# Two experts at a time: gate and up weights in 4 KB pieces, six PSUM banks on one group of columns

## The chip, the cores and the metric

The kernel runs on one core of a Trainium2 chip. The metric is the device time of one launch in microseconds. Before the change it is 2012.51 us, the median of three runs (2008.27 to 2016.11).

## The reference

One inference step of a two-layer decoder trunk in float32 for 256 prompt rows and 64 sample rows, 320 rows in all. Each layer has a mixer and a channel mixer. Layer 0's channel mixer is a dense SwiGLU. Layer 1's is a mixture of eight experts with two chosen per row, and the change lies there alone:

```python
def _swiglu(h, w_gate, w_up, w_down):
    return (jax.nn.silu(h @ w_gate) * (h @ w_up)) @ w_down
...
    for e in range(N_EXPERTS):
        out = out + combine[..., e:e + 1] * _swiglu(h, w_gate[e], w_up[e], w_down[e])
```

Each expert has a gate and an up matrix of 1024 x 2816 and a down matrix of 2816 x 1024, 34.6 MB together. The rows that an expert gets are gathered, and its result is scaled and scattered back.

## The kernel before, in words

The expert part is a row of jobs. A job streams one expert's weights from HBM through a ring of seven slots in SBUF (`MRAW`, 8 KB per partition and slot) and multiplies them on TensorE. The work of a job is cut into 35 pairs (`PAIRS`): 24 pairs for gate and up (`GPAIRS`), 11 for down. A slot holds one pair of one expert, filled by two DMAs (gate and up, or two row blocks of down).

There are two kinds of expert work. A *half* job has at most 64 rows and multiplies the raw float32 weights (`XEF2`, `PS[..., half_, ...]`, line 2922). A *split* job has up to 128 rows and multiplies a high part and a low part of the weights: ScalarE copies raw weights to a rounded high part (`both_hi_part`, line 1939), VectorE subtracts to get the low part (`both_lo_part`, line 1294), and TensorE runs three products (lines 2932, 2933 and 2939; 2962, 2963 and 2970 for down).

The jobs run in this order: one narrow job (0); `ONE` (a single expert whose rows take both the split and the half path from the same weights); `TWO` and `THREE`, each with two experts side by side, one half and one split (`stride == 2`); narrow job 6; and the extra jobs, of which these inputs have one. The narrow jobs (line 2988, 3006) load gate and up as one row block by 1024 (or 768) columns, in pieces of 4 KB (3 KB).

In `ONE`, `TWO` and `THREE` the 2816 columns are walked in six tiles: two of 512, two of 512, two of 384 (`cols_at`). A pair is two row blocks of 128 by one tile's 512 (384) columns, so four pairs finish a tile and a piece of a DMA is 2 KB (1.5 KB). Tile t uses three PSUM banks (gate, up, half result), and tiles take the two sets `EVEN_BANKS` and `ODD_BANKS` in turn. When a tile is finished (`p % 4 == 3`), ScalarE takes silu of the gate bank (line 1997) and copies the half bank (1998), and VectorE multiplies with the up bank (1527). The finished tile is later turned by TensorE (`turn`, `turn2`, line 2790) at pairs 4t+5 and 4t+6; down needs it turned. The first set (`banks[0]`) is also the accumulator of down.

Order is set by each engine's instruction stream and by semaphores. `load_two` on SyncE (lines 631 to 653) issues slot by slot: slot q of `TWO` or `THREE` is pair q // 2 of the half expert (q even) or the split expert (q odd), and its issue waits until slot q - 7 is free. A half slot is free when its half products are done (`m_used`); a split slot when its low part is made (`m_lo`). ScalarE at step p of `both_act` does first the finished tile's silu and copy, then the turned tiles' work, then the high part of pair p + 2; VectorE at step p does the product, the side work, then the low part of pair p + 2. So the high and the low part of pair p + 1 stand ahead of the work of a tile that finishes in pair p, and that of pair p + 2 behind it. At the last pair ScalarE scales the result out of the down banks (`YEH`, 2001 and 2003), VectorE makes the low parts (`YEL`, 1534 and 1536) and signals `y_made`. Beside its pairs TensorE does side work at fixed pairs: eight `combine`s of the job before (pairs 2 to 9), turns, places, picks, and the gathering fills for the next job at 24, 25, 28 and 30.

Of the kernel before, what the change touches and what calls it, by code (L numbers as in the profile page):

```python
# [20 lines left out]
F32 = mybir.dt.float32  # L21
# [4 lines left out]
ALU = mybir.AluOpType  # L26
# [3 lines left out]
P = 128  # L30
D = 1024
KD = D // P
# [30 lines left out]
def side_units(turns, others, start=0):  # L63
# [8 lines left out]
    for p in range(PAIRS):  # L72
# [13 lines left out]
SIDE_TWO, J_TWO = side_units([4 * t + 5 for t in range(TURNS)],  # L86
                             COMBINES + TURNS_BOTH + PLACES_BOTH + [(15, "pick2", 0), (19, "pick", 0)], J_ONE)
SIDE_THREE, J_THREE = side_units([4 * t + 5 for t in range(TURNS)],
                                 COMBINES + TURNS_BOTH + PLACES_BOTH + [(19, "pick", 0)], J_TWO)
# [16 lines left out]
class Both:  # L106
# [9 lines left out]
    half_next: bool  # L116

# [185 lines left out]
def build(nc, a, out):  # L303
    ctx = ExitStack()
    with ctx:
# [161 lines left out]
        SG2 = at("sg2", [P, 512], F32, O_H1 + 19968)  # L467
# [80 lines left out]
        def _(sp):  # L548
# [128 lines left out]
        def _(dve):  # L677
# [841 lines left out]
            def both_dve(both, then=None):  # L1519
# [3 lines left out]
                for p in range(PAIRS):  # L1523
                    if p < GPAIRS and p % 4 == 3:
# [106 lines left out]
        def _(act):  # L1631
# [357 lines left out]
            def both_act(both, then=None):  # L1989
# [3 lines left out]
                for p in range(PAIRS):  # L1993
                    if p < GPAIRS and p % 4 == 3:
# [3 lines left out]
                        A.activation(SG2[:, 0:w], PS[:, half_, 0:w], ACT.Copy).then_inc(copied2, 1)  # L1998
# [192 lines left out]
        def _(pe):  # L2191
# [643 lines left out]
            def side_both(both, p, before, then):  # L2835

                job, order = both.job, both.order
                for s, what, k in both.side[p]:
# [8 lines left out]
                    elif what == "turn2":  # L2847
                        pe.wait_ge(copied2, order * TURNS + (k + 1))
                        ins = turn(bank, SG2, tile_at(k)[1])
# [46 lines left out]
            def both_pe(both, before, then):  # L2896
# [44 lines left out]

                def down_both(p):
# [30 lines left out]
                for p in range(PAIRS):  # L2973
                    ins = gate_up_both(p) if p < GPAIRS else down_both(p)
                    ins.then_inc(m_used, 1)
                    side_both(both, p, before, then)
# [97 lines left out]
```

## Time and profile before

| | |
|---|---|
| Median of three runs | 2012.51 us |
| The profiled execution's own time | 2011.32 us |
| Its span | 2009.5 us |
| TensorE (PE) busy | 1913.1 us, 95% |
| VectorE (DVE) busy | 958.0 us, 48% |
| ScalarE (ACT) busy | 739.3 us, 37% |
| DMA queue of the weights | 458.02 MB, 65.2% of 16 engines' span |
| `TWO`, from its first to its last product | 1458.7 to 1637.2 us |
| `THREE` | 1637.2 to 1814.6 us |
| Narrow job 6 and the extra job | 1814.6 to 1992.4 us |

The profile comes from one execution, 1.2 us below the median. Busy shares are averages over stages with different limits, so a stage is read by its own stretch of the timeline: whether TensorE has idle time there, and at what rate the transfers run.

### The profile page before, as it was taken

The numbers are of one execution on the slowest core, as the hardware profiler recorded it, in microseconds if no ns is written. First come the engines' busy times: TensorE is split into PE (matmuls) and PEld (weight loads), VectorE is DVE, ScalarE is ACT, GpSimd is POOL, SyncE is SP. The second block draws the span as 40 slices with busy tenths as digits, with TensorE's granted clock in tenths as the row PEclk, the third lists the DMA queues.
The fourth block names the chain that finished last, engine by engine and source line by source line (L and its number), as shares of the span: only waits on it lengthen the run. The fifth ranks groups of instructions, "written<-read, shape, count | busy, mean of one in ns | idle before, by whom it ended". The sixth has DMA issues, their size and how long they took to land. (4 is left out here: it accounts for less than half of the span.)

```text
span 2009.5 us, 30899 instructions
## 1 busy us (share of the span) xinstructions
PE 1913.1 (95%) x12597; PEld 1474.3 (73%) x12597; DVE 958.0 (48%) x1320; ACT 739.3 (37%) x925; POOL 127.2 (6%) x169
## 2 busy tenths in 40 slices
PE   7999999998999989999999989899999999999797
PEld 5999899897999979998998963356556655653233
DVE  4477454456444354675545551255455455542011
ACT  4433334345334344343243431244444444441001
POOL 2200002300000003000023010000000000000000
PEclk9999999999999999999999999999999999999999
DMA  9635356573665637343566559957699999999995
GB/s 352 207 116 163 106 164 183 178 264 93 200 202 189 216 97 219 116 121 120 164 181 190 186 185 370 398 179 240 203 366 355 400 396 387 378 409 407 400 406 217
DMA packets 263678, 488.53 MB, mean 243 GB/s; under 512 B 16919, under 2 KB 161417, under 8 KB 263538
## 3 DMA queue, kind: packets, MB, share of 16 engines
q1 hardware_dynamic: 254080, 458.02, 65.2%
q0 software_dynamic: 9440, 28.50, 4.7%
q8 instruction: 100, 1.64, 0.3%
q14 instruction: 40, 0.33, 0.1%
q10 hardware_dynamic: 18, 0.04, 0.0%
HBM read 473.90 MB, written 12.59 MB: 242 GB/s over the span
## 5 line engine op out<-in xcount | busy, mean ns | idle before, releaser
L689 DVE TENSOR_TENSOR wlo<-raw,whi 128x1024 fp32r<-128x1024 f32 x244 | 289.1, 1212 | 312.9 <-ACT whi L1645 311.8
L2287 PE MATMUL ps<-h1h,whi 128*128 128x320 f32 x1248 | 385.6, 321 | 7.6 <-DVE h1l L796 3.9
L2288 PE MATMUL ps<-h1l,whi 128*128 128x320 f32 x1248 | 370.9, 309 | 0.0
L1294 DVE TENSOR_TENSOR mhi<-mraw,mhi 128x2048 fp32r<-128x2048 f32 (+1 forms) x105 | 227.8, 2169 | 187.7 <-ACT mhi L1939 172.8
L1645 ACT ACTIVATE whi<-raw 128x1024 fp32r<-128x1024 f32 x244 | 247.7, 1046 | 118.1 <-PE ps L2672 44.8
L2287 PEld LDWEIGHTS ps<-h1h,whi 128*128 128x128 f32 x1248 | 235.7, 189 | 24.2 <-issue 17.7
L1939 ACT ACTIVATE mhi<-mraw 128x2048 fp32r<-128x2048 f32 (+1 forms) x105 | 189.6, 1814 | 148.8 <-DMA mraw<-in_w_exp_up 72.8
L2288 PEld LDWEIGHTS ps<-h1l,whi 128*128 128x128 f32 x1248 | 235.8, 189 | 0.0
L2333 PE MATMUL ps<-h1h,wlo 128*128 128x320 f32 x1248 | 209.3, 310 | 0.0
L2333 PEld LDWEIGHTS ps<-h1h,wlo 128*128 128x128 f32 x1248 | 189.0, 188 | 0.4 <-issue 0.4
L2988 PE MATMUL ps<-mraw,xef 128*64 128x512 f32 (+1 forms) x576 | 125.6, 567 | 17.4 <-DMA mraw<-in_w_exp_up 15.2
L2922 PE MATMUL ps<-mraw,xef 128*64 128x512 f32 (+1 forms) x576 | 129.2, 569 | 1.7 <-DVE yel L1573 1.7
L2932 PE MATMUL ps<-mhi,xeh 128*128 128x512 f32 (+1 forms) x288 | 115.6, 401 | 0.1
L2933 PE MATMUL ps<-mhi,xel 128*128 128x512 f32 (+1 forms) x288 | 107.8, 374 | 0.0
L2932 PEld LDWEIGHTS ps<-mhi,xeh 128*128 128x128 f32 x288 | 53.9, 187 | 60.0 <-issue 44.6
L2988 PEld LDWEIGHTS ps<-mraw,xef 128*64 128x64 f32 x576 | 37.4, 136 | 81.6 <-issue 47.1
L3006 PE MATMUL ps<-mraw,gtf 128*64 128x512 f32 x264 | 64.7, 617 | 13.0 <-DMA mraw<-in_w_exp_down 12.3
L2287 PE MATMUL ps<-h2h,whi 128*128 128x320 f32 x256 | 77.0, 315 | 0.0
L2288 PE MATMUL ps<-h2l,whi 128*128 128x320 f32 x256 | 75.5, 309 | 0.0
L2922 PEld LDWEIGHTS ps<-mraw,xef 128*64 128x64 f32 x576 | 35.0, 136 | 52.3 <-issue 52.2
L2939 PE MATMUL ps<-mhi,xeh 128*128 128x512 f32 (+1 forms) x288 | 72.6, 373 | 0.6 <-DVE mhi L1294 0.6
L1493 DVE TENSOR_TENSOR gtf<-sgt,ps 128x256 f32<-128x256 f32 (+1 forms) x36 | 14.3, 398 | 112.4 <-ACT sgt L1985 112.4
(472 smaller groups left out, 2835.7 us busy)
## 6 DMA issues: line engine op xcount, KB each, us to landing
mraw<-in_w_exp_down SPq DMA_DIRECT2D x176, 512.0 KB, 12.2
raw<-in_w_in SPq DMA_DIRECT2D x128, 512.0 KB, 4.0
mraw<-in_w_exp_gate SPq DMA_DIRECT2D x128, 512.0 KB, 8.8
mraw<-in_w_exp_up SPq DMA_DIRECT2D x128, 512.0 KB, 11.4
raw<-in_w_ada SPq DMA_DIRECT2D x64, 512.0 KB, 3.8
mraw<-in_w_exp_gate SPq DMA_DIRECT2D x64, 384.0 KB, 6.3
mraw<-in_w_exp_up SPq DMA_DIRECT2D x64, 384.0 KB, 9.5
pause<-in_w_ada SPq DMA_DIRECT2D x32, 512.0 KB, 6.6
```

What stands on the lines that cost most here:

```text
L689: V.tensor_tensor(WLO[:, u % RAW_UNITS, 0:w], RAW[:, u % RAW_UNITS, 0:w], WHI[:, h % HI_UNITS, 0:w].bitcast(F32), ALU.subtract).then_inc(l ...
L1294: V.tensor_tensor(MHI[:, BOTH_HI + n % BOTH_LO, 0:w], MRAW[:, both.pair(n) % RAW_RING, 0:w], MHI[:, n % BOTH_HI, 0:w].bitcast(F32), ALU.su ...
L1645: A.activation(WHI[:, h % HI_UNITS, 0:w], RAW[:, u % RAW_UNITS, 0:w], ACT.Copy).then_inc(hi_made, 1)
L1939: A.activation(MHI[:, n % BOTH_HI, 0:w], MRAW[:, pair % RAW_RING, 0:w], ACT.Copy).then_inc(m_hi, 1)
L2287: M.matmul(out_, w, v[0], start=start, stop=False, skip_group_check=True)
L2288: M.matmul(out_, w, v[1], start=False, stop=False, skip_group_check=True)
L2333: ins = M.matmul(PS[:, 2 * j + m, 0:T], w[1][:, s], parts[0][:, k * T:(k + 1) * T], start=False, stop=(k == KD - 1), skip_group_check=True)
L2922: ins = M.matmul(PS[HALF * j:HALF * j + HALF, half_, 0:w], XEF2[:, k, :], raw_[:, (2 * j + n) * w:(2 * j + n + 1) * w], start=(k == 0), st ...
L2932: M.matmul(PS[:, bank, 0:w], XEH[:, k, :], hi_[:, s], start=(k == 0), stop=False)
L2933: M.matmul(PS[:, bank, 0:w], XEL[:, k, :], hi_[:, s], start=False, stop=False)
L2939: ins = M.matmul(PS[:, bank, 0:w], XEH[:, k, :], lo_[:, s], start=False, stop=(k == KD - 1))
L2988: ins = M.matmul(PS[HALF * j:HALF * j + HALF, GROUP_BANKS[g][2 * i], 0:w], XEF[:, k, :], MRAW[:, p % RAW_RING, s], start=(k == 0), stop=(k ...
```

## The change

In `TWO` and `THREE` (`ONE` stays as it was) a pair of gate and up is one row block of 128 by 1024 (768) columns, both tiles of a group at once; eight pairs finish a group. The six banks hold the two tiles of one group, three banks each. All of a group's silus, copies and products come at its eighth pair. The turns move to pairs 9, 11, 17, 19, 25 and 27 (`turn2` one pair later each). `SG2` gets a second buffer.

```diff
+TURN_GROUPED = [8 * (t // 2) + 9 + 2 * (t % 2) for t in range(TURNS)]
+TURNS_GROUPED = [(p + 1, "turn2", t) for t, p in enumerate(TURN_GROUPED)]
...
-                            (c0, w), k = cols_at(n // 4), 2 * (n % 4)
+                            (c0, w), k = GROUPS[n // KD], n % KD
                             rows = (wg, wu)[j][bass.ds(e, 1)].rearrange("e (k p) n -> p (e k) n", p=P)
-                            sp.dma_start(MRAW[:, slot, 2 * w * j:2 * w * (j + 1)].rearrange("p (k n) -> p k n", k=2),
-                                         rows[:, k:k + 2, c0:c0 + w]).then_inc(m_raw[slot], 16)
+                            sp.dma_start(MRAW[:, slot, 2 * w * j:2 * w * (j + 1)].unsqueeze(1),
+                                         rows[:, k:k + 1, c0:c0 + 2 * w]).then_inc(m_raw[slot], 16)
...
+                    if both.grouped() and p < GPAIRS and p % KD == KD - 1:
+                        w = GROUPS[p // KD][1]
+                        for i in range(2):
+                            dve.wait_ge(gate_out, both.tile(2 * (p // KD) + i))
+                            V.tensor_tensor(SG[:, i, 0:w], SG[:, i, 0:w], PS[:, both.banks[i][1], 0:w], ALU.mult)\
+                                .then_inc(prod_made, both.stride)
...
+                    if both.grouped() and p < GPAIRS and p % KD == KD - 1:
+                        w = GROUPS[p // KD][1]
+                        act.wait_ge(m_used, both.used(p) - 1)
+                        for i in range(2):
+                            A.activation(SG2[i][:, 0:w], PS[:, both.banks[i][2], 0:w], ACT.Copy).then_inc(copied2, 1)
+                        act.wait_ge(m_used, both.used(p))
+                        for i in range(2):
+                            A.activation(SG[:, i, 0:w], PS[:, both.banks[i][0], 0:w], ACT.Silu).then_inc(gate_out, both.stride)
...
+                def gate_up_grouped(p):
+                    g, k, w = p // KD, p % KD, GROUPS[p // KD][1]
...
+                    def half_products(i):
+                        if p == 0 and i == 1:
+                            pe.wait_ge(y_made, job + 1)
+                        if k == 0 and g:
+                            pe.wait_ge(copied2, order * TURNS + (2 * g + i - 1))
...
+                    def high_products(i):
+                        if k == 0 and g:
+                            pe.wait_ge(prod_made, both.tile(2 * g + i - 2))
...
+                    half_products(0)
+                    if p == 0:
+                        pe.wait_ge(m_hi, order * PAIRS + 1)
+                        high_products(0)
+                        pe.wait_ge(m_lo, order * PAIRS + 1)
+                        low_products(0)
+                        half_products(1).then_inc(m_used, 1)
+                        high_products(1)
+                        return low_products(1)
+                    half_products(1).then_inc(m_used, 1)
+                    pe.wait_ge(m_hi, order * PAIRS + (p + 1))
+                    for i in range(2):
+                        high_products(i)
+                    pe.wait_ge(m_lo, order * PAIRS + (p + 1))
+                    for i in range(2):
+                        ins = low_products(i)
+                    return ins
```

The wait on `y_made` stood at pair 4 of `TWO` and `THREE` before (`if p == (0 if before is None else 4)`). In the diff the block with `gate_out` waits is VectorE's, the one with `m_used` waits is ScalarE's, and `gate_up_grouped` is TensorE's. `down_both` is not edited; at its first row block it waits, ahead of the half products, for `copied2` of the fifth tile and for `prod_made` of the fifth tile (index 4).

## Rows read from the trace of the kernel before

**Rows 1.** Busy time by stretch: start:end, length, engines' busy us, clock, DMA share, GB/s.

```profile
1458.60:1637.20 178.60, 177.19 (x811) 106.41 (x810) 94.81 (x82) 74.94 (x66) 1.89 (x2) 1.00 1.02 379
1637.20:1814.60 177.40, 176.49 (x797) 104.43 (x796) 92.08 (x74) 77.03 (x65) 0.95 (x1) 1.00 1.04 391
...
1862.60:1990.00 127.40, 107.51 (x500) 38.15 (x501) 9.64 (x25) 10.03 (x23) 0.00 (x0) 0.99 0.97 381
```

**Rows 2.** The same view, shorter stretches with one kind of piece each.

```profile
1535.00:1550.00 15.00, 15.00 (x76) 9.65 (x74) 8.21 (x12) 7.88 (x8) 0.95 (x1) 1.00 0.91 308
1550.00:1570.00 20.00, 20.00 (x115) 14.38 (x114) 9.71 (x14) 7.94 (x9) 0.95 (x1) 1.00 1.05 376
1580.00:1620.00 40.00, 38.60 (x168) 21.78 (x167) 19.46 (x12) 17.34 (x16) 0.00 (x0) 1.00 1.03 409
1655.00:1714.00 59.00, 59.00 (x262) 35.14 (x259) 33.03 (x28) 25.72 (x22) 0.00 (x0) 1.00 1.05 387
1937.00:1951.00 14.00, 12.87 (x69) 4.67 (x65) 1.73 (x7) 1.58 (x3) 0.00 (x0) 1.00 1.03 402
```

**Rows 3.** Timeline, first pair of TWO: start, length, engine, line [idle before <-releaser].

```profile
1458.67 1.94 PE L2922 MATMUL ps<-mraw,xef 128*64 128x512 f32 x8
1458.78 0.69 ACT L2001 ACTIVATE yeh<-ps,sw 128x512 fp32r<-128x512 f32 x1 [2.88 <-PE ps L2970]
1458.85 2.29 DVE L1294 TENSOR_TENSOR mhi<-mraw,mhi 128x2048 fp32r<-128x2048 f32 x1 [7.41 <-PE ps L2970]
...
1462.38 0.74 DVE L1536 SCALAR_TENSOR_TENSOR yel<-ps,sw,yeh 128x512 fp32r<-128x512 f32 x1
...
1463.53 1.94 PE L2922 MATMUL ps<-mraw,xef 128*64 128x512 f32 x8
```

**Rows 4.** Timeline, pair 24 (the first of down) of TWO.

```profile
1574.27 0.49 PE L2790 MATMUL ps<-cf,sg 128*128 128x128 f32 x3
1578.44 1.94 PE L2953 MATMUL ps<-mraw,gtf 128*64 128x512 f32 x8
1579.17 1.91 ACT L1939 ACTIVATE mhi<-mraw 128x2048 fp32r<-128x2048 f32 x1 [3.42 <-DMA mraw<-in_w_exp_down]
1580.99 0.47 ACT L1997 ACTIVATE sg<-ps 128x384 f32<-128x384 f32 x1
1581.11 2.29 DVE L1294 TENSOR_TENSOR mhi<-mraw,mhi 128x2048 fp32r<-128x2048 f32 x1 [3.52 <-ACT mhi L1939]
1583.32 0.55 DVE L1527 TENSOR_TENSOR sg<-sg,ps 128x384 f32<-128x384 f32 x1
1584.51 0.60 PE L2732 MATMUL ps<-cf,xg 128*128 128x128 f32 x4
```

**Rows 5.** Timeline, pairs 0, 1 and 3 of THREE on TensorE, pair 0's high part.

```profile
1637.22 1.94 PE L2922 MATMUL ps<-mraw,xef 128*64 128x512 f32 x8
1637.22 1.91 ACT L1939 ACTIVATE mhi<-mraw 128x2048 fp32r<-128x2048 f32 x1 [3.51 <-DMA mraw<-in_w_exp_up]
1642.64 1.94 PE L2922 MATMUL ps<-mraw,xef 128*64 128x512 f32 x8
1654.25 1.94 PE L2922 MATMUL ps<-mraw,xef 128*64 128x512 f32 x8
```

**Rows 6.** Timeline, pair 24 of THREE.

```profile
1758.08 1.91 ACT L1939 ACTIVATE mhi<-mraw 128x2048 fp32r<-128x2048 f32 x1 [3.28 <-DMA mraw<-in_w_exp_down]
1758.12 1.94 PE L2953 MATMUL ps<-mraw,gtf 128*64 128x512 f32 x8
```

**Rows 7.** Timeline: TWO's pair 18, high part and TensorE's start (pair 18 of 384 columns).

```profile
1548.73 1.49 ACT L1939 ACTIVATE mhi<-mraw 128x1536 fp32r<-128x1536 f32 x1 [0.23 <-DMA mraw<-in_w_exp_up]
1554.33 1.51 PE L2922 MATMUL ps<-mraw,xef 128*64 128x384 f32 x8
```

**Rows 8.** Timeline, first product of narrow job 6, and its first idle time on data.

```profile
1814.64 1.08 PE L2988 MATMUL ps<-mraw,xef 128*64 128x512 f32 x4
...
1864.70 1.51 PE L2988 MATMUL ps<-mraw,xef 128*64 128x384 f32 x8 [0.57 <-DMA mraw<-in_w_exp_up]
```

More of the change, by code:

```diff
@@ L85 @@
                              COMBINES + TURNS_BOTH + PLACES_BOTH + [(15, "pick2", 0), (19, "pick", 0)], J_FIRST)
[L86 to L89, printed above, removed]
+TURN_GROUPED = [8 * (t // 2) + 9 + 2 * (t % 2) for t in range(TURNS)]
+TURNS_GROUPED = [(p + 1, "turn2", t) for t, p in enumerate(TURN_GROUPED)]
+SIDE_TWO, J_TWO = side_units(TURN_GROUPED,
+                             COMBINES + TURNS_GROUPED + PLACES_BOTH + [(15, "pick2", 0), (19, "pick", 0)], J_ONE)
+SIDE_THREE, J_THREE = side_units(TURN_GROUPED,
+                                 COMBINES + TURNS_GROUPED + PLACES_BOTH + [(19, "pick", 0)], J_TWO)
 assert JAUX % 2 == 0 and J_THREE == 5 * JAUX
@@ L116, with grouped @@
     half_next: bool
+    def grouped(self):
+        return self.stride == 2
     def used(self, p):
@@ L466, in build @@
         PM2 = at("pm2", [P, TT, P], F32R, O_H1 + 18432)
-        SG2 = at("sg2", [P, 512], F32, O_H1 + 19968)
+        SG2 = [at(f"sg2_{i}", [P, 512], F32, O_H1 + (19968, 16384)[i]) for i in range(2)]
         XG2 = at("xg2", [P, D], F32, O_H1 + 8192)
@@ L1523, in both_dve @@
                 for p in range(PAIRS):
-                    if p < GPAIRS and p % 4 == 3:
+                    if both.grouped() and p < GPAIRS and p % KD == KD - 1:
[4 more added lines that the diff above has]
+                                .then_inc(prod_made, both.stride)
+                    if not both.grouped() and p < GPAIRS and p % 4 == 3:
                         t, w = p // 4, cols_at(p // 4)[1]
@@ L2848, in side_both @@
                         pe.wait_ge(copied2, order * TURNS + (k + 1))
-                        ins = turn(bank, SG2, tile_at(k)[1])
+                        ins = turn(bank, SG2[k % 2 if both.grouped() else 0], tile_at(k)[1])
                     elif what == "place":
@@ L2940, in gate_up_both, with low_products @@
                     return ins
+                def gate_up_grouped(p):
+                    g, k, w = p // KD, p % KD, GROUPS[p // KD][1]
+                    hi_, lo_ = MHI[:, p % BOTH_HI, :], MHI[:, BOTH_HI + p % BOTH_LO, :]
+                    raw_ = half_ready(p)
+                    def half_products(i):
[3 more added lines that the diff above has]
+                            pe.wait_ge(copied2, order * TURNS + (2 * g + i - 1))
+                        for j in range(2):
+                            ins = M.matmul(PS[HALF * j:HALF * j + HALF, both.banks[i][2], 0:w], XEF2[:, k, :],
+                                           raw_[:, (2 * j + i) * w:(2 * j + i + 1) * w], start=(k == 0), stop=(k == KD - 1),
+                                           skip_group_check=True)
+                        return ins
+                    def high_products(i):
+                        if k == 0 and g:
+                            pe.wait_ge(prod_made, both.tile(2 * g + i - 2))
+                        for j in range(2):
+                            o_, s = PS[:, both.banks[i][j], 0:w], slice((2 * j + i) * w, (2 * j + i + 1) * w)
+                            M.matmul(o_, XEH[:, k, :], hi_[:, s], start=(k == 0), stop=False)
+                            M.matmul(o_, XEL[:, k, :], hi_[:, s], start=False, stop=False)
+                    def low_products(i):
+                        for j in range(2):
+                            s = slice((2 * j + i) * w, (2 * j + i + 1) * w)
+                            ins = M.matmul(PS[:, both.banks[i][j], 0:w], XEH[:, k, :], lo_[:, s], start=False, stop=(k == KD - 1))
+                        return ins
+                    half_products(0)
[14 more added lines that the diff above has]
+                        ins = low_products(i)
+                    return ins
@@ L2973, in both_pe @@
                 for p in range(PAIRS):
-                    ins = gate_up_both(p) if p < GPAIRS else down_both(p)
+                    if p >= GPAIRS:
+                        ins = down_both(p)
+                    else:
+                        ins = gate_up_grouped(p) if both.grouped() else gate_up_both(p)
                     ins.then_inc(m_used, 1)
```

4 lines of the change are left out of this document (2 added, 2 removed).

## The prediction

> **What bounds the kernel now.** I read the busy time by stretch first. In `TWO` and `THREE` TensorE is busy 177.2 of 178.6 us and 176.5 of 177.4 us, while the 16 DMA engines are full as well, at 379 and 391 GB/s; after 1862.6 TensorE idles 20 of 127 us and the transfers alone set the pace [rows 1]. So both engines are nearly the bound in the changed stretch, and which one matters must be read pair by pair.
>
> The transfers move 376 GB/s in 1.5 KB pieces, 387 in 2 KB, 402 in 3 KB and 409 in 4 KB [rows 2]. From 1535 to 1550 they fall to 308 GB/s at a share of 0.91 while TensorE has no idle time: there the queue waits for free slots, and TensorE is the bound [rows 2]. From 1550 on they are full, 1.4 us of TensorE's time is lost between 1580 and 1620 [rows 2], and the high part of pair 24 starts only when its data land [rows 4]. `THREE` begins late on data as well [rows 5]. From there the transfers run full to the end; TensorE first idles for data again at 1864.7, in narrow job 6 [rows 8].
>
> So I keep two delays against the kernel before: L, how much later TensorE is, and S, how much later the stream of weights is. The end follows S, because the last 127 us wait for data [rows 1, 8]. L counts where it moves S through the ring of seven slots.
>
> **Pieces.** A pair of two experts is 2.10 MB at 512 columns and 1.57 MB at 384. At 387 and 376 GB/s they take 5.42 and 4.18 us; at 409 and 402 they take 5.13 and 3.91 us, so 0.29 and 0.27 us are saved per pair [rows 2]. In `THREE` that is 16 x 0.29 + 8 x 0.27 = 6.8 us. In `TWO` the saving up to 1550 is worth nothing, because the slots bound the transfers there; the 20 us after it shrink by 20 x (1 - 376/402) = 1.3 us. The whole of it is 8.1 us, and it is real only where the transfers don't wait for slots.
>
> The Trainium skill, DMA: Bandwidth & Descriptors, section Specifications, puts the smallest transfer for line rate at 512 B, so by it 2 KB and 4 KB pieces should run alike; the 387 against 409 GB/s disagree, and the measurement decides. It is the third rival below.
>
> **Start of TWO.** Pair 0 now needs both bank sets. The second set holds the down result of the job before, and `y_made` comes 1462.38 + 0.74 - 1458.67 = 4.45 us after TensorE has finished that job [rows 3]. A pair takes 1463.53 - 1458.67 = 4.86 us [rows 3]; before, its wait for `y_made` stood at pair 4 and cost nothing. Now half of pair 0 (2.43 us) comes before the wait and half behind it: 4.45 + 0.05 + 2.43 = 6.93 us, L = +2.1. Nothing else waits behind it but slot 0's release. Until pair 16 TensorE never idles, so L stays +2.1, and as the ring bounds the transfers around 1545, S = +2.1 there too.
>
> **Group ends at pairs 8 and 16.** The next group overwrites the banks just finished. ScalarE copies both half banks while the high products run, then needs 0.1 + 0.6 us for the first silu and VectorE 0.1 + 0.7 us for its product (at 384 columns 0.47 and 0.55 [rows 4]; a third more at 512), 1.5 us in all. TensorE has 1.94 us of half products to do first [rows 3], and side work of 0.7 us at pairs 7 and 15. I take 0. It holds only if ScalarE and VectorE are free, that is if the next pair's data landed some 4 us before the group's end; otherwise see the second rival. Bounds: 0 to 3 us for each of four.
>
> **Pair 24.** The same happens at the first down pair, but its waits stand ahead of its half products, so nothing hides them. And the order on ScalarE and VectorE is: high part of 24, silus, then low part of 24, products. In `TWO` the data of pair 24 landed at 1579.17, after TensorE had begun the pair (1578.44), and the silu ran behind the 1.91 us copy, the product behind the 2.29 us subtraction [rows 4]. Before, nobody waited for that product. Now: TensorE gets there 2.1 us later and 0.8 us earlier, as two turns (0.4 each, [rows 4]) go behind pair 24: 1579.7. The data land at 1579.17 + 2.1 - 1.3 = 1580.0. Then 1.91 + 2.29 + 0.55 gives 1584.8 for the start of pair 24, L = +6.4 there. Down itself took 1637.22 - 1578.44 = 58.8 us [rows 4, 5]; its work is 11 x 4.86 + four fills (0.5 net of the 0.60 busy, [rows 4]) + two turns = 56.3 us, so 2.5 us were waits for data. These go, because TensorE is now later than the data, and two turns are added: 57.1 us. End of `TWO` at 1641.9, L = +4.7. Bounds of the new wait: 1.3 us (data early: silu and product alone) to 6.5.
>
> **Start of THREE.** From pair 0 to pair 3 took 17.03 us before [rows 5]; pair 0's 5.42 us holds 0.56 us of waiting for data. After: 6.93 (as in `TWO`) + 4.86 + 4.86 + 0.73 for the combine = 17.4 us, the waits for data gone. L = +5.1. The combine's 0.73 is what 17.03 leaves when three pairs at 5.42 are taken off, within 0.1. Until pair 23 TensorE is busy throughout (59.00 of 59.00 us [rows 2]) and keeps L = +5.1.
>
> **The stream in THREE.** S comes in at 2.1 - 1.3 = +0.8 and falls by 0.29 us a pair while TensorE stays 5 us late: the data soon run into the ring's limit. Seven slots are 3.5 pairs; where the ring was the bound before, pair 18's data came 1554.33 - 1548.73 = 5.6 us before TensorE wanted them [rows 7]. Before, that lead in `THREE` was 0 at both ends ([rows 5]: high part and pair start together; [rows 6]: 1758.08 and 1758.12). So after the first pairs S follows L less the lead gained. From pair 20 on the transfers of down take 5.13 us a pair against 4 us of TensorE's 384-column pairs, which uses the lead up again, as before. Net of it I estimate a gain of 2.4 us in lead: S = 5.1 - 2.4 = +2.7 at pair 24. Bounds: a gain of 8 (ring never felt) to 0, S = -3 to +5.
>
> Pair 24: TensorE is there at 1758.12 + 5.1 - 0.8 = 1762.4 [rows 6], data at 1760.8; the silu waits for the copy's end at 1762.7, then 2.29 + 0.55 give 1765.6, L = +7.5. Down took 1814.64 - 1758.12 = 56.5 us [rows 6, 8], of which 11 x 4.86 + 2 x 0.5 + 0.8 = 55.3 is work; with two more turns 56.1. L = +7.1 at the end.
>
> **Narrow jobs.** L is 4.4 us beyond S. TensorE was ahead of its data from 1864.7 on [rows 8], so it catches up; but for some pairs the ring now holds back the transfers, which I put at 1.3 us (bounds 0 and 4.4). S at the end = +4.0.
>
> **Sum.** 2011.3 (the profiled execution's own time) + 4.0 = 2015.3; the median of the runs is 1.2 above that execution, so 2016.5.
>
> **Rivals.**
> 1. The transfers' gain arrives whole. For it: the stream is full from 1550 to the end and the end waits for it [rows 1, 2]. Against: TensorE is busy just as fully, and gets 13 us of new waits. S = -8.1: 2012.5 - 8.1 = 2004.4. It decides where the ring is never felt in `THREE`, that is if the lead can grow to 13 us.
> 2. Slower: silu and product queue behind the next pair's high and low part at pairs 8 and 16 too. Price: 1.91 + 2.29 + 0.7 + 0.7 less the 1.94 of half products and 0.7 of side work, 3 us, at four group ends: 12 us, nearly all passed on, 2016.5 + 11 = 2027.5. Point: the next pair's data land less than 2 us before the group's last product. Before, leads in `THREE` were 0 to 4 us; against it speaks that the new wait at the start gives TensorE 5 us more of lead.
> 3. Pieces don't set the rate (the rule above): S doesn't fall by 1.3 in `TWO`, nor by 0.8 on `THREE`'s last loads: 2.1 us more, 2018.6.
> 4. New waits only use time that was lost to data before (2.5 + 1.7 + 1.2 us) and the ring passes none of the rest on: 2012.5.
>
> **Numbers.** Forecast 0.45, rival 1 0.20, rival 2 0.15, rival 3 0.07, rival 4 0.13. A measurement of this kernel tells 0.5% (10 us) from no change. Rival 1 lies 8 us below, so I give it 0.08 of faster, and 0.02 come from elsewhere: 0.10. Slower: rival 2 whole but 0.02, and 0.07 of the tails of the forecast and rival 3: 0.20. Within: 0.70. The forecast's own range is 2012 to 2022; with rival 1 below and most of rival 2 above, 2004 to 2027.
>
> **What would show it.** The stretch of `THREE`'s 512-column pairs at about 395 to 409 GB/s instead of 387; TensorE idle some 2 us in pair 0 of both steps, on VectorE's `yel`; idle 3 to 5 us ahead of the first down product (line 2953 before), on VectorE's `sg` product; no idle time at pairs 8 and 16; first product of narrow job 6 some 7 us later relative to the start of `TWO`, and TensorE's next wait for data later than 1864.7. It would be wrong if that first product comes less than 4 us later, if the transfers show 409 GB/s with share 1.0 all through `THREE` (rival 1), or if TensorE idles over 1 us at pairs 8 and 16 (rival 2).

## The result and the profile after

The changed kernel takes 2020.59 us (median of 8 runs, 2015.18 to 2022.31), the kernel before 2013.2 us in the same set (8 runs, 2008.27 to 2016.11). The ratio is 1.0035, 95% interval 1.0021 to 1.0048. The same kernel, timed again in a later set, took 2017.83 us, ratio 1.0022 (1.0007 to 1.0037). So the change costs 4 to 7 us, 0.2 to 0.35%. The forecast of 2016.5 us, 4.0 above the kernel before, has the right sign and its range holds the result; the amount was put 3 us too low against the first set and by 0.4 us against the second.

The profiled execution took 2015.18 us, the lowest of its eight. Its `TWO` begins at 1455.61 instead of 1458.67, 3.1 us early, and the edit touches nothing ahead of `TWO`. I therefore count from the first product of `TWO`. To the first product of narrow job 6 it is 363.89 us, 355.97 before [rows 3, 8]: +7.9. To the end of the span it is 557.8 us, 550.8 before: +7.0. The repeat's profile gives +7.7 and +4.3. Two kernels were profiled twice (this one and `a_all2`): the distance to job 6 repeats within 0.3 us, that from job 6 to the end within 2.5 us.

The busy time by stretch after the change, in the columns of [rows 1]: `TWO`, `THREE`; then parts of `THREE` and the stretches at pair 24 of either step.

```profile
1455.60:1638.20 182.60, 177.41 (x811) 107.30 (x810) 95.14 (x82) 76.88 (x67) 3.02 (x2) 0.99 0.98 377
1638.20:1819.40 181.20, 176.03 (x797) 105.20 (x796) 93.01 (x74) 73.82 (x64) 0.94 (x1) 0.99 1.00 385
...
1656.00:1715.00 59.00, 59.00 (x263) 35.10 (x262) 31.65 (x27) 24.43 (x20) 0.00 (x0) 1.00 1.01 386
1643.60:1680.00 36.40, 36.40 (x156) 20.85 (x154) 18.63 (x15) 13.40 (x7) 0.00 (x0) 1.00 1.01 398
1718.00:1738.00 20.00, 19.81 (x99) 12.72 (x96) 10.45 (x12) 8.49 (x9) 0.00 (x0) 1.00 0.93 322
...
1580.40:1583.00 2.60, 2.60 (x8) 0.56 (x8) 0.71 (x2) 1.91 (x1) 0.00 (x0) 0.68 1.02 408
1583.00:1585.00 2.00, 2.00 (x7) 1.59 (x6) 1.77 (x1) 0.00 (x0) 0.00 (x0) 0.56 1.04 414
1762.50:1766.00 3.50, 3.46 (x9) 0.91 (x9) 1.61 (x2) 1.91 (x1) 0.00 (x0) 0.55 1.03 411
```

Against [rows 1] the two steps are 4.0 and 3.8 us longer with nearly the same busy time on TensorE: it now idles 5.2 us in each, 1.4 and 0.9 before. `THREE`'s 512-column stretch, where nothing idles, moves 386 GB/s, and 387 before [rows 2]. Only the share fell, from 1.05 to 1.01. The 4 KB pieces did run faster, 398 GB/s at first, but then the ring was full and the transfers waited, down to 322 GB/s at a share of 0.93. The last three lines show something I had not foreseen: after the wait at pair 24 TensorE's granted clock is 0.55 to 0.68, which is its level of 1.2 GHz with a part at 2.4.

The DMA queue's own waits in `TWO` and `THREE` (total, number and longest, in us) say the same. This is its wait, ahead of a load of gate and up, for a slot that TensorE still reads, first in the kernel before and then in the changed one:

```profile
SPq L645 <- PE ps L2922: 90.1, 36, 4.1
```

```profile
SPq L652 <- PE ps L2976: 131.5, 42, 6.5
```

TensorE's waits from 1450 to 1900 of the changed kernel, as total, number and longest:

```profile
PE ps L3082 <- DMA mraw<-in_w_exp_down: 7.9, 5, 6.0
PE ps L3026 <- DVE sg L1535: 7.0, 2, 3.6
PE ps L2976 <- DVE yel L1549: 2.5, 2, 1.2
...
PE ps L2987 <- DVE sg L1535: 0.2, 1, 0.2
```

The second and third lines are the new waits: 7.0 us in two for VectorE's product ahead of the first down product (line 3026, 2953 before), and 2.5 us for `yel` in pair 0. The group ends at pairs 8 and 16 (line 2987) cost 0.2 us. The timeline of the changed kernel (start, length, engine, line) shows pair 0 of `TWO`, pair 24 of `TWO`, pair 24 of `THREE`, TensorE's first long wait for data, and its first one for data of the extra job's gate and up:

```profile
1455.61 1.08 PE L2976 MATMUL ps<-mraw,xef 128*64 128x512 f32 x4
...
1459.31 0.74 DVE L1549 SCALAR_TENSOR_TENSOR yel<-ps,sw,yeh 128x512 fp32r<-128x512 f32 x1
...
1460.11 1.08 PE L2976 MATMUL ps<-mraw,xef 128*64 128x512 f32 x4 [1.25 <-DVE yel L1549]
...
1462.70 1.94 PE L2976 MATMUL ps<-mraw,xef 128*64 128x512 f32 x8
...
1575.42 1.92 ACT L1952 ACTIVATE mhi<-mraw 128x2048 fp32r<-128x2048 f32 x1 [3.63 <-DMA mraw<-in_w_exp_down]
...
1575.90 0.86 PE L2994 MATMUL ps<-mhi,xeh 128*128 128x384 f32 x4
...
1577.24 0.85 ACT L2011 ACTIVATE sg<-ps 128x384 f32<-128x384 f32 x2
...
1577.37 2.29 DVE L1301 TENSOR_TENSOR mhi<-mraw,mhi 128x2048 fp32r<-128x2048 f32 x1 [3.79 <-ACT mhi L1952]
1577.98 0.87 ACT L2014 ACTIVATE sg<-ps 128x384 f32<-128x384 f32 x2
...
1579.58 1.01 DVE L1535 TENSOR_TENSOR sg<-sg,ps 128x384 f32<-128x384 f32 x2
...
1580.38 2.77 PE L3026 MATMUL ps<-mraw,gtf 128*64 128x512 f32 x8 [3.62 <-DVE sg L1535]
...
1587.26 1.94 PE L3026 MATMUL ps<-mraw,gtf 128*64 128x512 f32 x8
...
1757.58 1.92 ACT L1952 ACTIVATE mhi<-mraw 128x2048 fp32r<-128x2048 f32 x1 [3.60 <-DMA mraw<-in_w_exp_down]
...
1762.55 3.47 PE L3026 MATMUL ps<-mraw,gtf 128*64 128x512 f32 x8 [3.41 <-DVE sg L1535]
...
1768.89 1.94 PE L3026 MATMUL ps<-mraw,gtf 128*64 128x512 f32 x8
...
1878.85 1.97 PE L3082 MATMUL ps<-mraw,gtf 128*64 128x512 f32 x4 [5.99 <-DMA mraw<-in_w_exp_down]
...
1907.50 1.08 PE L3064 MATMUL ps<-mraw,xef 128*64 128x512 f32 x4 [0.63 <-DMA mraw<-in_w_exp_up]
```

Read it at pair 24 of `TWO`: TensorE's last product of pair 23 ends at 1576.76. ScalarE is in the copy of pair 24 until 1577.34, then copies the two half banks (line 2011) and takes the two silus (line 2014), until 1578.85. VectorE spends 2.29 us on the low part of pair 24, until 1579.66, before it turns to the product, so the low part ends last; TensorE starts at 1580.38. Eight products that take 1.94 us at 2.4 GHz then take 2.77 us, and 3.47 in `THREE`. The pair took 6.88 us in `TWO` and 6.34 in `THREE`; without the slow clock 5.4 (it has a fill in it) and 4.86.

### The profile page after: what moved, and what is told of

Same layout as the page of the kernel before. It is cut to its first block and busy times, and to the rows that moved or that the text cites. A ratio compares the mean times of both kernels' runs of the same rounds, so it can differ in the third digit from the quotient of the medians.

```text
span 2013.4 us, 30891 instructions
## 1 busy us (share of the span) xinstructions
PE 1914.8 (95%) x12597; PEld 1477.1 (73%) x12597; DVE 959.2 (48%) x1320; ACT 738.2 (37%) x925; POOL 128.0 (6%) x169
## 5 line engine op out<-in xcount | busy, mean ns | idle before, releaser
L3064 PE MATMUL ps<-mraw,xef 128*64 128x512 f32 (+1 forms) x576 | 124.7, 566 | 11.7 <-DMA mraw<-in_w_exp_up 8.9
L3064 PEld LDWEIGHTS ps<-mraw,xef 128*64 128x64 f32 x576 | 37.8, 136 | 74.6 <-issue 48.4
L2976 PE MATMUL ps<-mraw,xef 128*64 128x512 f32 (+1 forms) x384 | 86.6, 570 | 2.5 <-DVE yel L1549 2.5
L3082 PE MATMUL ps<-mraw,gtf 128*64 128x512 f32 x264 | 65.9, 629 | 17.1 <-DMA mraw<-in_w_exp_down 16.5
L2987 PE MATMUL ps<-mhi,xeh 128*128 128x512 f32 (+1 forms) x192 | 77.2, 402 | 0.2 <-DVE sg L1535 0.2
L3026 PE MATMUL ps<-mraw,gtf 128*64 128x512 f32 x264 | 66.3, 624 | 7.0 <-DVE sg L1535 7.0
L2988 PE MATMUL ps<-mhi,xel 128*128 128x512 f32 (+1 forms) x192 | 71.8, 374 | 0.0
L2987 PEld LDWEIGHTS ps<-mhi,xeh 128*128 128x128 f32 x192 | 36.0, 187 | 41.5 <-issue 35.2
L2378 PE MATMUL ps<-whi,h1h 128*128 128x256 f32 x256 | 63.9, 287 | 0.0
```

The lines of the kernel that those rows point to most:

```text
L2976: ins = M.matmul(PS[HALF * j:HALF * j + HALF, both.banks[i][2], 0:w], XEF2[:, k, :], raw_[:, (2 * j + i) * w:(2 * j + i + 1) * w], start=( ...
L2987: M.matmul(o_, XEH[:, k, :], hi_[:, s], start=(k == 0), stop=False)
L2988: M.matmul(o_, XEL[:, k, :], hi_[:, s], start=False, stop=False)
L3026: ins = M.matmul(PS[HALF * h:HALF * h + HALF, down[2], :], GTF2[:, kf, :], raw_[:, (2 * (kf % 2) + h) * 512:(2 * (kf % 2) + h + 1) * 512], ...
L3064: ins = M.matmul(PS[HALF * j:HALF * j + HALF, GROUP_BANKS[g][2 * i], 0:w], XEF[:, k, :], MRAW[:, p % RAW_RING, s], start=(k == 0), stop=(k ...
```

## The experiments

The table gives, in us, three distances in each profiled execution and the timing against the kernel before in the same set. "Job 6" is the first product of narrow job 6. In b_start alone the first product of `TWO` itself comes behind a wait; its first distance counts that wait (4.53 us) in. In `a_24` and the three `a_all2` kernels the idle time stands one step later, ahead of the same pair's high products.

| kernel | first product of `TWO` to job 6 | job 6 to the end | idle ahead of first down product, `TWO` + `THREE` | median | ratio (95% interval) |
|---|---|---|---|---|---|
| before | 355.97 | 194.9 | 0 | | |
| after | 363.89 | 193.9 | 7.0 | 2020.59 | 1.0035 (1.0021 to 1.0048) |
| after_again | 363.71 | 191.4 | 8.5 | 2017.83 | 1.0022 (1.0007 to 1.0037) |
| b_start | 366.82 | 194.8 | 0 | 2021.09 | 1.0055 (1.0036 to 1.0074) |
| b_wait24 | 362.42 | 191.6 | 9.3 | 2016.43 | 1.0022 (1.0004 to 1.0039) |
| b_delay6 | 356.06 | 209.1 | 0 | 2024.19 | 1.0072 (1.0051 to 1.0094) |
| a_2kb | 368.80 | 191.4 | 9.2 | 2020.63 | 1.0044 (1.0027 to 1.0062) |
| a_order24 | 356.80 | 194.0 | 3.0 | 2012.85 | 1.0001 (0.9990 to 1.0012) |
| a_24 | 356.68 | 193.2 | 2.1 | 2011.72 | 0.9992 (0.9978 to 1.0005) |
| a_start2 | 363.76 | 191.2 | 8.3 | 2011.99 | 1.0005 (0.9989 to 1.0022) |
| a_all2 | 354.44 | 194.8 | 2.1 | 2007.94 | 0.9979 (0.9966 to 0.9992) |
| a_all2_2kb | 354.40 | 192.5 | 2.1 | 2009.91 | 0.9990 (0.9978 to 1.0002) |
| a_all2_again | 354.69 | 192.9 | 2.1 | 2009.13 | 0.9987 (0.9975 to 0.9999) |
| a_warm24 | 366.10 | 193.4 | see text | 2019.30 | 1.0032 (1.0016 to 1.0048) |

The timings of one kernel repeat to about 0.15%, so differences of 3 us between kernels are read from the first distance, and the timings settle only the larger ones.

### The two waits alone, on the kernel before

`b_start` moves the wait on `y_made` from pair 4 to pair 0:

```diff
-                    if p == (0 if before is None else 4):
+                    if p == 0:
                         pe.wait_ge(y_made, job + 1)
```

> The kernel before, with one line changed: TWO and THREE wait for y_made ahead of pair 0 instead of ahead of pair 4. Theory (TensorE's new waits, passed on to the weight stream through the ring): TensorE idles 4.5 us ahead of pair 0 of both; the stream waits for slots in TWO and is 4 to 5 us later from there; the whole time is 5 to 7 us longer, with TensorE some 7 us later at the end of THREE. Rival (a wait there only uses time that was lost to data before): under 2 us longer.

Timeline of b_start, pair 0 of `TWO` and of `THREE`:

```profile
1461.82 3.68 PE L2922 MATMUL ps<-mraw,xef 128*64 128x512 f32 x8 [4.53 <-DVE yel L1536]
...
1646.86 3.68 PE L2922 MATMUL ps<-mraw,xef 128*64 128x512 f32 x8 [6.32 <-DVE yel L1536]
```

TensorE idles 4.53 and 6.32 us, and the products after it take 3.68 us instead of 1.94. Counted from the end of the job before, job 6 is late by 10.9 us (366.82 - 355.97), the end of the span by 10.8 (4.53 + 557.1 - 550.8), and the timing says 0.55%, 11.1 us. So the wait reaches the end whole, as far as the 2.5 us tell by which the last stretch repeats; it speaks against the rival that the stream's slack takes it up. My expectation of 5 to 7 us was too low: it had `THREE`'s wait at 4.5 us where it was 6.32, and let the ring swallow a part. The wait costs more than in the changed kernel, where half of pair 0 stands ahead of it.

`b_wait24` makes the first down product wait for the last tile instead of the fifth:

```diff
-                            pe.wait_ge(copied2, order * TURNS + (TURNS - 1))
-                            pe.wait_ge(prod_made, both.tile(TURNS - 2))
+                            late = 1 if both.stride == 2 else 0
+                            pe.wait_ge(copied2, order * TURNS + (TURNS - 1 + late))
+                            pe.wait_ge(prod_made, both.tile(TURNS - 2 + late))
```

> The kernel before, with pair 24 of TWO and THREE waiting ahead of its half products for the copy and product of the last tile, as the changed kernel's has to. Theory: TensorE idles 4 to 5 us there because the product stands behind the low part of pair 24 on VectorE, and then runs 3.4 us at half clock; at the end of THREE it is 5 us later; the stream of weights takes on only what exceeds the slack of the ring, so the whole time is 0 to 2 us longer. Rival (a TensorE delay is passed on whole): 5 us longer. Rival (the product is there 1.3 us after the group's end): TensorE idles 1.3 us and nothing changes.

TensorE's waits in b_wait24, the line of the first down product:

```profile
PE ps L2954 <- DVE sg L1527: 9.3, 2, 5.1
```

Idle 5.1 and 4.2 us, job 6 late by 6.4 us, the end of the span by 3.2 (554.0 against 550.8), and the timing 0.22% up, 4.4 us (0.8 to 7.8). That lies between the theory (0 to 2 us) and the rival (5 us, passed on whole), nearer to the rival, and doesn't separate them. The wait at pair 24 alone, without the new pieces and groups, makes most of the 7.9 us of the change.

### How much of a delay the ring passes on

`b_delay6` adds 17 products that nobody reads ahead of pair 2 of narrow job 6 in the kernel before:

```diff
+                    if side is SIDE and before == "both" and p == 2:
+                        for _ in range(17):
+                            M.matmul(PS[:, 3, 0:512], ident, CF[:, 0:512], start=True, stop=True)
```

> The kernel before, with 17 matmuls of 512 columns that nobody reads ahead of pair 2 of narrow job 6: TensorE is 8 us later from there, the stream of weights not at all. It measures how much of a TensorE delay the ring passes on. Theory: slack of about 4 us, so the stream loses 4 us around narrow pairs 9 to 20 and the whole time is 3 to 5 us longer. Rival (no slack): 8 us longer. Rival (all hidden, since the last 120 us wait for data): under 1 us longer.

Timeline of b_delay6, the added products:

```profile
1817.88 14.86 PE L2998 MATMUL ps<-cf 128*128 128x512 f32 x34
```

Busy time of b_delay6 in the stretch in which they and the pairs after them run:

```profile
1822.00:1832.00 10.00, 10.00 (x25) 4.41 (x24) 0.00 (x0) 0.00 (x0) 0.00 (x0) 1.00 0.53 213
1832.00:1842.00 10.00, 10.00 (x42) 3.57 (x42) 1.46 (x3) 0.00 (x0) 0.00 (x0) 1.00 0.62 210
```

The added products took 14.86 us, about twice what I had sized. The end came 14.4 us later, measured from `TWO`'s first product (565.2 against 550.8), though the tail of this kernel waits for data [rows 1, 8]. The transfers fall to 210 GB/s at once. So 0.5 us of the delay was swallowed, give or take the 2.5 us by which the tail repeats. The timing, +0.72% or 14.5 us (10 to 19), points the same way. It speaks against a slack of 4 us, which would have left 11 us, but a small slack isn't excluded.

### What the pieces are worth

`a_2kb` keeps the changed kernel's order, with two pieces of 2 KB in place of one of 4 KB in the first two groups (the tiles of a group then lie 1024 columns apart, and the turns follow them):

```diff
-                            sp.dma_start(MRAW[:, slot, 2 * w * j:2 * w * (j + 1)].unsqueeze(1),
-                                         rows[:, k:k + 1, c0:c0 + 2 * w]).then_inc(m_raw[slot], 16)
+                                sp.dma_start(MRAW[:, slot, 2 * w * j:2 * w * (j + 1)].rearrange("p (i n) -> p i n", i=2),
+                                             rows[:, k, 0:2048].rearrange("p (i n) -> p i n", i=2)[:, :, c1:c1 + 512])
```

> The changed kernel with the order of work, waits and banks as they are, but the first two groups of TWO and THREE made of tiles that lie 1024 columns apart, so that their pieces are 2 KB again (the third group keeps 3 KB). Theory (in the changed kernel the ring bounds the stream in THREE, so the faster pieces buy little): 0 to 2 us longer than the changed kernel, 7 to 9 us longer than before; the stream at 387 GB/s in THREE's first pairs. Rival (the pieces' 4.6 us in THREE and 1.3 in TWO are won in full and only masked by the waits): 5 us longer than the changed kernel, 12 longer than before. Rival (2 KB and 4 KB run alike): no difference.

Busy time of a_2kb in `THREE`'s 512-column stretch, and its timeline at pair 24 of `THREE`:

```profile
1660.00:1719.00 59.00, 59.00 (x264) 34.89 (x262) 31.14 (x26) 24.45 (x19) 0.00 (x0) 1.00 1.05 385
```

```profile
1764.68 1.91 ACT L1963 ACTIVATE mhi<-mraw 128x2048 fp32r<-128x2048 f32 x1 [5.17 <-DMA mraw<-in_w_exp_down]
...
1769.63 3.56 PE L3037 MATMUL ps<-mraw,gtf 128*64 128x512 f32 x8 [5.37 <-DVE sg L1546]
```

With 2 KB the same stretch moves 385 GB/s, with 4 KB 386; only the share differs, 1.05 and 1.01. In these 59 us the pieces are worth nothing. Their gain comes at pair 24 of `THREE`, whose data land 2 us later with 2 KB, reckoned from TensorE's last product ahead of it, and so does the product behind the copy: idle 5.37 us instead of 3.41. At pair 24 of `TWO` the data are as early as with 4 KB (119.98 us after `TWO`'s first product, 119.81).

Job 6 is 4.9 us later than in the changed kernel, which is the price that the rival had set, but 2.0 us at most are the pieces'. The rest is the slow clock: pair 24 of `TWO` took 8.0 us instead of 6.88, and 1.6 us are a stretch at 1.2 GHz in `THREE`'s pair 0, after a wait that left the clock up in the changed kernel:

```profile
1646.36 1.75 PE L2987 MATMUL ps<-mraw,xef 128*64 128x512 f32 x4 [1.25 <-DVE yel L1560]
```

The timing can't separate the two kernels, 1.0044 and 1.0035.

### Moving the queue at pair 24

`a_order24` puts the high and the low part of pair 24 behind the silus and the products of the last group:

```diff
+                    if both.grouped() and p == GPAIRS - 1:
+                        both_lo_part(both, GPAIRS)
-                    if p + BOTH_LO < PAIRS:
+                    if p + BOTH_LO < PAIRS and not (both.grouped() and p + BOTH_LO == GPAIRS):
                         both_lo_part(both, p + BOTH_LO)
...
+                    if both.grouped() and p == GPAIRS - 1:
+                        both_hi_part(both, GPAIRS)
                     if p + 2 < PAIRS:
-                        both_hi_part(both, p + 2)
+                        if not (both.grouped() and p + 2 == GPAIRS):
+                            both_hi_part(both, p + 2)
```

> The changed kernel with one change of order: the high and the low part of pair 24 of TWO and THREE are made behind the silus and products of the last group instead of ahead of them. Theory (the product is late because it stands behind VectorE's low part of pair 24): TensorE's idle time ahead of the first down product falls from 3.6 and 3.4 us to 1.3 us, and the stretch at half clock after it goes; TensorE is some 7 us less late at the end of THREE less what then waits for data, so 4 to 6 us shorter than the changed kernel, 1 to 3 us longer than before. Rival (the late product was covered by late data anyway): idle time moves to the high products and nothing changes.

Timeline of a_order24, pair 24 of `TWO`:

```profile
1582.47 1.02 DVE L1535 TENSOR_TENSOR sg<-sg,ps 128x384 f32<-128x384 f32 x2 [3.80 <-ACT sg L2016]
...
1583.28 1.94 PE L3031 MATMUL ps<-mraw,gtf 128*64 128x512 f32 x8 [1.50 <-DVE sg L1535]
```

The idle time is 1.50 us in either step instead of 3.62 and 3.41, the eight products take 1.94 us again, and job 6 comes 7.1 us earlier than in the changed kernel. The idle time fell by 4.0 us; the slow clock's 1.5 us twice is the other 3. The timing is 1.0001, about 7 us less than the changed kernel's and a little more than the 4 to 6 expected: what is left of the change's cost, 0.8 us at job 6, the timing can't tell from nothing.

`a_24` adds to it that TensorE waits for `prod_made` behind the half products of pair 24, which don't read it:

```diff
-                            pe.wait_ge(prod_made, both.tile(TURNS - 2))
+                            if not both.grouped():
+                                pe.wait_ge(prod_made, both.tile(TURNS - 2))
...
+                    if both.grouped() and p == GPAIRS:
+                        pe.wait_ge(prod_made, both.tile(TURNS - 2))
                     pe.wait_ge(m_hi, order * PAIRS + (p + 1))
```

> The same, and in pair 24 the wait for the product stands behind the half products instead of ahead of them. Theory: no idle time of TensorE at pair 24, 1 to 2 us shorter again than with the order alone: between 1 us longer and 1 us shorter than before. Rival (the ring keeps the stream late from TWO's start on): still 4 us longer than before.

TensorE's waits in a_24 show why it brings only 0.1 us more at job 6:

```profile
PE ps L2981 <- DVE yel L1549: 2.5, 2, 1.2
PE ps L3043 <- ACT mhi L1954: 2.1, 2, 1.0
```

The wait for the product is gone, and 1.0 us in either step goes to the high part of pair 24, which had been put behind the silus. The wait changed its name from `sg` to `mhi`, where I had expected none.

### The start of a step

`a_start2` lets VectorE make `YEL` ahead of the next step's first low part, and TensorE do the half products of pair 1's first tile before the wait on `y_made`:

```diff
                     if p == PAIRS - 1:
-                        if then is not None:
-                            both_lo_part(then, 0, both)
                         for h in range(2):
...
+                        if then is not None:
+                            both_lo_part(then, 0, both)
...
                     if p == 0:
                         pe.wait_ge(m_hi, order * PAIRS + 1)
                         high_products(0)
-                        pe.wait_ge(m_lo, order * PAIRS + 1)
-                        low_products(0)
+                        gate_up_grouped(1, first_half=True)
                         half_products(1).then_inc(m_used, 1)
                         high_products(1)
+                        pe.wait_ge(m_lo, order * PAIRS + 1)
+                        low_products(0)
```

> The changed kernel with the start of TWO and THREE reordered: VectorE makes the low parts of the result (y_made) ahead of pair 0's low part, and TensorE does the first tile's half and high products of pair 0 and the first tile's half products of pair 1 before it waits for y_made; pair 24 as in the changed kernel. Theory: the 2.2 us lost at each start become about 0.2; 2 to 4 us shorter than the changed kernel, the rest being lost to data or to pair 24. Rival (the starts cost nothing, as data are late there anyway): the same time as the changed kernel.

TensorE's waits in a_start2:

```profile
PE ps L3030 <- DVE sg L1535: 8.3, 2, 4.4
...
PE ps L2976 <- DVE yel L1547: 0.6, 2, 0.3
```

The wait for `yel` falls from 2.5 to 0.6 us, and the one at pair 24 rises from 7.0 to 8.3. Job 6 comes at 363.76 us, as before the edit (363.89). The time saved at the start was waited away again at pair 24, where the data and the product set the time. The timing, 1.0005, would say that it helps by the 2 to 4 us expected, but no milestone of the profile moved (555.0 us to the end, 557.8 and 555.1 in the changed kernel's two profiles), and the repeats differ by 0.13%. I call this timing inconclusive.

`a_all2` joins the three edits, `a_all2_again` is the same kernel once more, and `a_all2_2kb` is `a_all2` with the 2 KB pieces of `a_2kb`.

> Both repairs of pair 24 and the reordered start together. Theory (the faster pieces are worth up to 8 us once TensorE is not made to wait, of which TensorE's own work leaves 5, the time that it lost to data before): 2 to 5 us shorter than the kernel before, with TensorE busy throughout TWO and THREE. Rival (the pieces gain nothing at all, since TensorE's work is the bound): the same time as before.

> The version with all three repairs once more, beside the changed kernel on one chip: 3 to 6 us shorter than the kernel before and 9 to 12 shorter than the changed one; TWO and THREE together 354.4 us. Rival: its first 0.2% below the kernel before was chance, and it lies within 0.1% of it.

> The version with both repairs of pair 24 and the reordered start, but with 2 KB pieces in the first two groups of TWO and THREE. It prices the pieces where TensorE doesn't wait for anything else. Theory (in that version the stream keeps ahead of TensorE only thanks to the faster pieces): TensorE waits for data again at the start of THREE and at pair 24, and TWO and THREE take 1.5 to 4 us longer together than with 4 KB pieces, about what the kernel before takes. Rival (the pieces are worth nothing, as TensorE's work is the bound): within 0.5 us.

Busy time of `TWO` and `THREE` in a_all2:

```profile
1459.60:1637.40 177.80, 176.30 (x811) 106.40 (x810) 94.61 (x82) 77.41 (x67) 3.02 (x2) 1.00 0.99 382
1637.40:1814.00 176.60, 174.91 (x797) 104.64 (x796) 92.91 (x74) 74.79 (x64) 0.94 (x1) 1.00 1.01 394
```

The same in a_all2_2kb:

```profile
1457.60:1635.40 177.80, 176.30 (x811) 106.40 (x810) 95.18 (x82) 77.53 (x67) 3.02 (x2) 1.00 1.01 381
1635.40:1812.00 176.60, 174.91 (x797) 104.65 (x796) 92.35 (x74) 74.36 (x64) 0.95 (x1) 1.00 1.04 395
```

With both waits mended the order of the change beats the kernel before: 2007.94 us, ratio 0.9979 (0.9966 to 0.9992), and 0.9987 (0.9975 to 0.9999) when repeated, 2.6 to 4.2 us. The second interval only just leaves out no change. TensorE still idles 1.5 and 1.7 us in the two steps, where I had expected it busy throughout. Now the start is worth something, 2.2 us at job 6 against `a_24` (354.44 and 356.68), since nothing later waits it away. 2 KB and 4 KB pieces in the first two groups give the same lengths and the same busy time of TensorE to 0.01 us, 354.40 and 354.44 us to job 6, against the theory that data would be waited for again. TensorE is the bound there, and the faster pieces only lower the share, 1.01 for 1.04 in `THREE`.

### Is it idle time that lowers the clock?

`a_warm24` gives TensorE products that nobody reads while it waits at pair 24:

```diff
                             pe.wait_ge(copied2, order * TURNS + (TURNS - 1))
+                            if both.grouped():
+                                s = slots_of(both.side, "turn")[TURNS - 2]
+                                pe.wait_ge(m_aux_out, AHEAD + s - 1)
+                                for _ in range(4):
+                                    M.matmul(PS[:, 4 + s % 2, 0:512], ident, CF[:, 0:512], start=True, stop=True)
                             pe.wait_ge(prod_made, both.tile(TURNS - 2))
```

> The changed kernel with four matmuls (0.87 us each, by the delay experiment) that nobody reads in TensorE's wait ahead of the first down product of TWO and THREE: the wait for the product is the same, TensorE is not idle in it. It tells the wait itself from the stretch at half clock behind it. Theory (the half clock follows the idle time and costs 1.5 us in pair 24 of each): no half clock there, pair 24 takes 5.4 us in TWO and 4.9 in THREE instead of 6.9 and 6.3, TensorE 2 to 3 us less late at the end of THREE, and 2 to 3 us shorter than the changed kernel. Rival (the clock falls whatever TensorE does there): no difference.

Timeline of a_warm24, the added products of `TWO` and of `THREE` and what follows in `THREE`:

```profile
1583.27 5.37 PE L3027 MATMUL ps<-cf 128*128 128x512 f32 x8 [2.05 <-issue]
...
1767.13 3.67 PE L3027 MATMUL ps<-cf 128*128 128x512 f32 x8 [1.44 <-issue]
...
1770.73 1.94 PE L3031 MATMUL ps<-mraw,gtf 128*64 128x512 f32 x8
...
1775.54 1.94 PE L3031 MATMUL ps<-mraw,gtf 128*64 128x512 f32 x8
```

In `THREE` they began after 1.44 us of idle time, the clock stayed at 2.4 GHz, and pair 24 took 4.81 us instead of 6.34. In `TWO` they began after 2.05 us, and the clock fell some 1 us after they had begun: they took 5.37 us instead of 3.67. The added products are longer than the wait they fill, so job 6 comes 2.2 us later than in the changed kernel and the timing, 1.0032, shows neither a gain nor the 2 to 3 us that I had expected.

> The changed kernel unaltered, to see how far the stretch from TWO's first product to the end repeats: 557.8 us in its first profile. Theory: within 2 us of it, of which most lies in the two narrow jobs, and TWO and THREE together 363.9 us within 1.

That run repeats the changed kernel, for the spread. Its idle time at pair 24 of `TWO` was 4.82 us where the first profile had 3.62, and job 6 came at 363.71 us against 363.89. Its timeline at pair 24 of `THREE`:

```profile
1769.18 1.94 PE L3026 MATMUL ps<-mraw,gtf 128*64 128x512 f32 x8 [3.65 <-DVE sg L1535]
```

The same wait as before, a little longer, and this time the clock stayed at 2.4 GHz: pair 24 took 4.81 us, as with the added products. So two executions of one kernel price the slow stretch, 6.34 less 4.81 or 1.5 us, and at the same time they take its proof from `a_warm24`: that the clock stayed up in its `THREE` need not be the added products' work. Whether filling a wait keeps the clock up stays open.

## Why the prediction was right, and where it was not

The steps in its own order, against the changed kernel's first profile.

- **What bounds.** Right in its main point, that L counts and the transfers' gain does not arrive. `a_all2_2kb` shows it sharply: pieces of half the size in the first two groups, no difference.
- **Pieces.** Rates of 398 to 414 GB/s were seen where the ring allowed. The gain in `THREE` was used up by waiting for slots within the first pairs, as the forecast said. Rival 1 (2004.4) fell. Rival 3, that the size doesn't set the rate, fell too: `a_2kb` needs a share of 1.05 for what 4 KB pieces move at 1.01, and its data at pair 24 of `THREE` are 2 us later. The Trainium skill, DMA: Bandwidth & Descriptors, section Specifications, puts the smallest transfer for line rate at 512 B; pieces of four and eight times that still differ here, 387 and 409 GB/s [rows 2], and the measurement decides.
- **Start of TWO.** Pair 0 took 7.09 us (1462.70 - 1455.61), 4.86 before: L = +2.2, forecast +2.1.
- **Group ends.** 0.2 us, forecast 0. Rival 2 (2027.5) fell: the half products cover silu and product as counted.
- **Pair 24 of TWO.** L = +5.0, forecast +6.4. Named cause and line were right: the product waits behind the next pair's copy and low part. The term that was off is S: I had put the data 0.8 us later than before, they came 0.7 us earlier (119.81 us after `TWO`'s first product, 120.50 before [rows 3, 4]). In the repeat they came at 121.04, 0.5 later than before, and L was +6.2: most of this miss is what two executions of one kernel differ by.
- **Down of TWO.** 57.9 us, forecast 57.1. The slow clock (1.5 us) more than explains the 0.8 us too many; L at the end of `TWO` is +4.1 (forecast +4.7).
- **THREE.** Pairs 0 to 3 took 17.56 us, forecast 17.4. At pair 24 TensorE's start is late by 7.5 us (forecast +7.5) and the data by 2.6 (forecast +2.7). L at the end is +7.9, forecast +7.1; the slow clock's 1.5 us more than cover the excess.
- **Narrow jobs.** The step that was mis-sized. I let the ring hold the transfers back by 1.3 us, so that 4.0 of L = +7.1 arrived and 3.1 were swallowed. TensorE's first wait for the extra job's gate and up came 88.95 us after job 6 before and 88.0 (87.3 in the repeat) after, so 7.0 and 6.1 of 7.9 and 7.7 us were still there: 0.9 to 1.6 swallowed. At the end it is +7.0 and +4.3 in the profiles and +7.1 and +4.4 us by the timings, on average 5.7. `b_delay6` and `b_start` point the same way with larger delays, 14.4 of 14.9 and 10.8 of 10.9 us arrived; `b_wait24` doesn't, with 3.2 of 6.4 in its profile. The transfers say how, in the two windows below.
- **The clock.** Not in the forecast at all. It costs 1.5 us in each step here, 3 of the 7.9, and in the repeat 1.5 in `TWO` alone. In the first profile the data's coming early in `TWO` made up for it, so the lateness at job 6 came out only 0.8 us off, in part by luck.

Busy time of the kernel before, from 29 to 48 us after job 6's first product, and its timeline at the first wait for the extra job's gate and up:

```profile
1843.60:1862.60 19.00, 19.00 (x103) 7.58 (x99) 2.74 (x10) 2.35 (x5) 2.63 (x4) 1.00 1.03 404
```

```profile
1903.59 1.08 PE L2988 MATMUL ps<-mraw,xef 128*64 128x512 f32 x4 [0.62 <-DMA mraw<-in_w_exp_up]
```

The same 19 us of the changed kernel:

```profile
1848.50:1867.50 19.00, 19.00 (x105) 7.56 (x101) 2.73 (x10) 2.34 (x5) 2.62 (x4) 1.00 1.00 367
```

TensorE is as busy, and the transfers run at 404 GB/s before and at 367 after: they wait for slots that a late TensorE frees. My error was to read TensorE's idle time after 1864.7 [rows 8] as slack of the kernel. It is slack of TensorE, and the transfers that end it had been held up by the ring in the 50 us ahead.

Rival 4, that only time lost to data before would be used up (2012.5), fell: both timings lie above no change. What stays open is how much of the lateness is lost in the last 85 us: two executions of the same kernel differ by up to 2.5 us from job 6 to the end, which is as much as the question is about.

## What to carry to other kernels

When work is grouped so that a result is first needed right away, look at what stands ahead of it in the queues of the engines that make it: here one prefetch copy and one subtraction for the next pair, both early enough, cost 7 us with the slow clock that followed the waits, and moving them behind cost at most 1 us of waiting in each step. A faster transfer pays only where the consumer doesn't bound it; test that by slowing the transfer alone. With a ring of few slots a late consumer makes late transfers, also in a stretch whose end waits for data. And one execution doesn't show what an edit did to the clock: the changed kernel, profiled a second time, kept its clock up in `THREE` without the added products of `a_warm24`.

## What the hardware showed that I had not expected

TensorE's clock fell to 1.2 GHz after idle times of 3.41, 3.62, 4.53, 5.37 and 6.32 us, but also after one of 2.05 us (`a_warm24`, `TWO`) and one of 1.25 us (`a_2kb`, `THREE`'s pair 0). It did not after 1.44 and 1.50 us, nor after 3.38 (`b_start`, job 6), 3.65 (the repeat, `THREE`) and 3.78 us (`a_all2_again`, job 6). In `TWO` and `THREE` no fall came without idle time ahead, but the length of the wait alone doesn't say whether one comes, even in the same kernel. After a fall, eight products of 512 columns took 2.77 to 3.68 us instead of 1.94, and the pair 1.5 us longer in the changed kernel. So a wait of 3.5 us cost 5 in one execution and 3.5 in another. The Trainium skill, TensorE: Matmul & The Clock Gate, section What's actually happening, names these two levels and ties the lower one to idle time; the traces here agree in both.

By piece size the transfers gave 387 GB/s with 2 KB and 409 with 4 KB [rows 2], and the changed kernel showed 408 to 414 where slots were free. Where the ring bound them, piece size showed in the share alone.
